# A hybrid attention block: the first MLP product of two row tiles moved into the attention of the last tile

**Trace summary.** How to read it: one execution, slowest core, us unless ns; L and a number is a source line. 1 busy time by engine, 2 the same in 40 slices (tenths; PEclk the granted TensorE clock), 3 DMA queues, 4 the chain that set the end, 5 groups by cost and what they waited for, 6 DMA issues and landing times.

```text
span 2157.0 us, 50593 instructions; the slowest of 8 cores (2139.4 to 2157.0 us)
## 1 busy us (share of the span) xinstructions
PE 1942.9 (90%) x18327; PEld 1138.3 (53%) x18534; DVE 752.2 (35%) x1582; ACT 1327.9 (62%) x1896; POOL 361.2 (17%) x416
## 2 busy tenths in 40 slices
PE   4777987899999989899988998997988989999998
PEld 2444664466666656555655555554555434444443
DVE  5656655655555645001131215123100721011111
ACT  3444763477777767798899888885898221212131
POOL 8212210111011110001100111010000312222221
PEclk9999998999999999999999999997799989999999
DMA  6776874577757685834443445256321552020201
GB/s 146 209 214 171 204 198 137 141 197 187 185 142 175 164 184 140 220 115 125 125 140 111 126 123 163 84 124 169 95 85 43 153 199 79 20 79 20 78 1 59
DMA packets 150633, 287.42 MB, mean 133 GB/s; under 512 B 45084, under 2 KB 93111, under 8 KB 147192
## 3 DMA queue, kind: packets, MB, share of 16 engines
q1 hardware_dynamic: 140386, 253.70, 40.9%
q0 software_dynamic: 8800, 29.84, 8.7%
q10 hardware_dynamic: 1206, 0.63, 0.2%
HBM read 239.83 MB, written 82.51 MB: 149 GB/s over the span
## 4 chain that ended last, share of the span: by engine, by line
PE 66%; ACT 16%; issue 6%; DMA 5%; DVE 5%; SPq 1%; ACTq 0%; POOL 0%; DVEq 0%; another core or an unknown queue 0%; POOLq 0%
PE yb L1065 19%; ACT PT L1474 14%; PE sp L1198 14%; PE oa L1221 7%; PE sp L1065 6%; PE sp L1267 5%; PE oa L1065 3%; PE oa L1267 3%; PE yb L1267 2%; PE yb L1244 2%; DMA KTf<-kfst_k 1%; DMA KT<-KR 1%; DMA X<-x1t 1%; PE yb L1087 1%; DMA KTm<-kust 1%
## 5 line engine op out<-in xcount | busy, mean ns | idle before, releaser
L1474 ACT ACTIVATE PT<-sp 128x1024 bf16<-128x1024 f32 x960 | 934.8, 1022 | 181.9 <-PE sp L1198 164.8
L1198 PE MATMUL sp<-QQ,KT 96*128 96x512 bf16 (+12 forms) x3328 | 645.5, 303 | 79.5 <-ACT PT L1474 45.3
L1221 PEld LDWEIGHTS oa<-VV,PT 128*128 128x128 bf16 x7680 | 362.1, 98 | 194.0 <-issue 21.1
L1221 PE MATMUL oa<-VV,PT 128*128 128x65 bf16 x7680 | 398.1, 195 | 7.7 <-DVE rd L1677 7.0
L1198 PEld LDWEIGHTS sp<-QQ,KT 96*128 96x128 bf16 (+1 forms) x3328 | 226.6, 98 | 190.8 <-issue 128.7
L1065 PE MATMUL yb<-h2T,wG 128*128 128x512 bf16 x573 | 141.1, 382 | 4.8 <-DMA h2T<-HOS 3.1
L1880 POOL TENSOR_TENSOR mgT<-mtmp 128x512 bf16<-128x512 f32 x32 | 40.5, 1266 | 497.0 <-DVE mtmp L1698 497.0
L1845 POOL COPY hTo<-hT 128x256 bf16<-128x256 bf16 x64 | 58.8, 939 | 356.8 <-DVE hT L1340 325.6
L1486 ACT ACTIVATE rl<-sp 128x512 bf16<-128x512 f32 x80 | 47.6, 597 | 106.4 <-PE sp L1065 100.8
L1065 PE MATMUL yb<-wfv,hT 128*128 128x512 bf16 x406 | 103.1, 397 | 10.6 <-DVE qmst L1340 3.7
L1677 DVE RECIPROCAL rd<-oa 128x4 f32<-128x4 f32 x64 | 11.5, 179 | 287.2 <-PE oa L1221 287.1
(11 more groups left out here) (346 smaller groups left out, 2476.1 us busy)
## 6 DMA issues: line engine op xcount, KB each, us to landing
xt<-xb SPq DMA_DIRECT2D x64, 512.0 KB, 6.4
VV<-Vm SPq DMA_DIRECT2D x40, 520.0 KB, 5.2
VV<-Vf SPq DMA_DIRECT2D x40, 520.0 KB, 4.4
KT<-KTm SPq DMA_DIRECT2D x80, 256.0 KB
KT<-KTf SPq DMA_DIRECT2D x80, 256.0 KB
KT<-KR SPq DMA_DIRECT2D x80, 128.0 KB
Vf<-vst SPq DMA_DIRECT2D x16, 520.0 KB, 5.1
Vm<-vmst SPq DMA_DIRECT2D x16, 520.0 KB, 6.7
```

Source lines behind the costliest of these rows:

```text
L1198: i = e.matmul(SP[sp][:, off:off + N], lhsT=KT[0:dk, n % NKV, (kb % 16) * 128:(kb % 16 + 1) * 128], rhs=QQ[0:dk, u % NQ, c0:c0 + N], start ...
L1221: i = e.matmul(OA[a][:, s * 65:(s + 1) * 65], lhsT=p128, rhs=VV[:, n // 2 % NVV, vo:vo + 65], start=new, stop=(last and blocks == 1))
L1474: i = e.activation(out=dst, in_=src, func=AF.Exp, scale=float(96 ** -0.5) if pr < 4 else 0.125)
```

**Timings so far.**

- time, median of 3 runs: 2162.47 us
- the profiled execution: its time, span of its slowest core: 2158.55 us, 2157.0 us
- TensorE matmuls (PE) busy: 1942.9 us, 90%
- ScalarE (ACT) busy: 1327.9 us, 62%
- VectorE (DVE) busy: 752.2 us, 35%
- GpSimd (POOL) busy: 361.2 us, 17%
- DMA, mean over the span: 133 GB/s, 287.42 MB
- exponentials, line 1474, 128x1024: 960, 1022 ns each

**Reference program.**

```python
h = rms_norm(x, ln_pre_mix)
c_q, c_kv, k_r, fq, fk, fv, f_logit, ga, gb = split(h @ w_in + b_in)
# mixer A: latent attention, 8 heads of 64+32 (rotary part shared), values of 64
o_mla = causal_attention(q_mla, k_mla, v_mla, 96 ** -0.5)
# mixer B: forgetting attention, 8 heads of 64, logit bias F_t - F_s
o_fox = causal_attention(q_fox, k_fox, v_fox, 64 ** -0.5, cumsum(log_sigmoid(f_logit)))
merged = sigmoid(ga) * (o_mla @ w_o_mla) + sigmoid(gb) * (o_fox @ w_o_fox)
x = x + rms_norm(merged @ w_out, ln_post_mix)
h2 = rms_norm(x, ln_pre_mlp)
m = square(relu(h2 @ w_ff1)) @ w_ff2          # 1024 -> 4096 -> 1024
out = x + rms_norm(m, ln_post_mlp)            # x is (2, 8192, 1024) float32
```

**Change tried.** The gates of tiles 3, 2, 1 are all made first and go through DRAM; only tile 0's stay on the core. `FF1` of tiles 0 and 1 is mixed into the y steps of tiles 1 and 2 in the last tile's attention: ReLU on VectorE, square on GpSimd into a small ring, stored to DRAM two blocks at a time (`a_st`). After the attention `FF1` of tile 2 runs beside tile 3's part; then `FF2` of tiles 2, 0, 1 (the latter two load their activations back, `a_ld`, one 128-row part as soon as the tile before has used it), then `FF1` and `FF2` of tile 3. The filler is now spread to the attention's end (before: over its first seven eighths). The transposed MLP input has one staging buffer in place of two, and the first-product weights load earlier.

```diff
+LAST = (2, 0, 1, 3)
     def gate(j, oc):
...
-        if j == 3:
-            P.on("sp", 1000, "sg_st", oc)
+        if j:
+            P.on("sp", 1000, "sg_st", j, oc)
...
+    def FF1_out(j, oc):
+        y(1750, "FF1", j, oc)
+        P.on("dve", 250, "FF1_ev", j, oc)
+        P.on("pool", 1000, "sq", j, oc)
+        if oc % 2:
+            P.on("sp", 1200, "a_st", j, oc // 2)
+    def mixed(a, b):
+
+        total = [sum(c for c, _ in x) for x in (a, b)]
+        spent, at, out = [0.0, 0.0], [0, 0], []
+        while at[0] < len(a) or at[1] < len(b):
+            i = 0 if at[1] == len(b) or at[0] < len(a) and spent[0] * total[1] <= spent[1] * total[0] else 1
+            step = (a, b)[i][at[i]]
+            out.append(step)
+            spent[i] += step[0]
+            at[i] += 1
+        return out
+    loads = [pool_now("wout_ld", i) for i in range(8)] + [pool_now("ff1_ld", i) for i in range(4)]
+    for j in (3, 2, 1):
+        for oc in range(8):
+            ps.append((3.5, lambda j=j, oc=oc: gate(j, oc)))
+            if oc % 2:
+                ps.append((0.0, loads.pop(0)))
     ps += ot_steps(0)
...
+    first = post_steps(0)
+    ps += first[:16] + [(0.0, pool_now("ff1_ld", 4 + i)) for i in range(4)] + ot_steps(1) + first[16:]
     ps.append((0.0, lambda: P.on("sp", 0, "h2_ld", 0)))
+    for j in (1, 2):
+        steps = post_steps(j)
+        steps = steps[:10] + (ot_steps(2) if j == 1 else []) + steps[10:]
+        head = 6 if j == 1 else 0
+        ps += steps[:head]
+        ps += mixed([(1.75, lambda j=j, oc=oc: FF1_out(j - 1, oc)) for oc in range(32)], steps[head:])
+        ps.append((0.0, lambda j=j: P.on("sp", 0, "h2_ld", j)))
...
-    merge(xs3[:n_p * 7], ps, end=0.97)
-    for _, step in xs3[n_p * 7:]:
-        step()
+    merge(xs3, ps, end=1.0)
...
-    sf_ = [(1.75, lambda oc=oc: with_banks([2, 3, 4, 5], cnt_f, lambda: FF1(0, oc, "pool" if oc % 4 == 3 else "dve"))) for oc in range(32)]
+    sf_ = [(1.75, lambda oc=oc: with_banks([2, 3, 4, 5], cnt_f, lambda: FF1(2, oc, "pool" if oc % 4 == 3 else "dve"))) for oc in range(32)]
...
-    for j in range(4):
-        if j:
+    P.on("sp", 0, "h2_ld", 3)
+    for j in LAST:
+        if j == 3:
             for oc in range(32):
                 FF1(j, oc, "pool" if oc % 2 else "dve")
...
+            if j in (2, 0):
+                P.on("sp", 0, "a_ld", LAST[LAST.index(j) + 1], t)
...
                 elif name == "h2_ld":
                     j, = ix
-                    sp.wait_ge(*done("H2_st", j, 2))
                     sp.wait_ge(*done("H2_st", j, 3))
-                    sp.wait_ge(*done("gate", 2, 7, 1))
+                    sp.wait_ge(*done("gate", 0, 7, 1))
                     if j:
                         sp.wait_ge(*done("FF1", j - 1, 31))
...
+                elif name == "a_st":
+                    j, u = ix
+                    for oc in (2 * u, 2 * u + 1):
+                        sp.wait_ge(*done("sq", j, oc))
+                    e.dma_start(out=A[j].rearrange("p (t k c) -> p t k c", t=4, k=32)[:, :, 2 * u:2 * u + 2, :], in_=ast[:, u % 2]).then_inc(*signal(*task))
+                elif name == "a_ld":
+                    j, t = ix
+                    for u in (14, 15):
+                        sp.wait_ge(*done("a_st", j, u))
+                    sp.wait_ge(*done("FF2", LAST[LAST.index(j) - 1], t, 1))
+                    if 4 * j + t:
+                        sp.wait_ge(*done("a_ld", *prev4(j, t, 1)))
+                    e.dma_start(out=aT[:, t].rearrange("p k c -> p (k c)"), in_=A[j][:, t * 4096:(t + 1) * 4096]).then_inc(*signal(*task))
```

More of the change, by code:

```diff
@@ L36 @@
     "kr_st": lambda p: 0, "kfx_st": lambda p: p % 2, "qfx_st": lambda q: 0, "qf_st": lambda k, m: m % 2, "qm_st": lambda k, t: 0,
-    "sg_st": lambda oc: oc % 2, "kt_ld": lambda n: n % NKV, "vv_ld": lambda n: n % NVV, "q_ld": lambda n: n % NQ,
+    "sg_st": lambda j, oc: oc % 2, "kt_ld": lambda n: n % NKV, "vv_ld": lambda n: n % NVV, "q_ld": lambda n: n % NQ,
     "o_st": lambda v: v % 2, "ot_ld": lambda j, m: m,
-    "sg_ld": lambda oc: oc % 2, "xo_ld": lambda j, t: 0, "x1_st": lambda j, t: t % 2, "h2_ld": lambda j: 0, "H2_st": lambda j, t: t % 2,
+    "sg_ld": lambda j, oc: oc % 2, "xo_ld": lambda j, t: 0, "x1_st": lambda j, t: t % 2, "h2_ld": lambda j: 0, "H2_st": lambda j, t: 0,
     "w2_ld": lambda kc: kc // 8, "x1_ld": lambda j, t: t % 2, "out_st": lambda j, t: t % 2, "rope_ld": lambda k: k % 2,
     "wfk_ld": lambda m: m, "wfq_ld": lambda m: 0, "wg_ld": lambda g: g // 4, "wo_ld": lambda i: i // 4, "wout_ld": lambda kc: 0,
-    "ff1_ld": lambda kc: 0, "ff2_cast": lambda i: 0, "tab_st": lambda k: 0, "ho_st": lambda k: 0, "ho_ld": lambda j: 0,
+    "ff1_ld": lambda kc: 0, "ff2_cast": lambda i: 0, "tab_st": lambda k: 0, "ho_st": lambda k: 0, "ho_ld": lambda j: 0, "a_st": lambda j, u: u % 2, "a_ld": lambda j, t: 0,
 }
@@ L48 @@
     "setup_pool": ("identf", "onesm", "vones", "pads", "ones_rows", "ropetab"), "setup_dve": ("consts", "posf", "rope0", "colb_ev", "gbcA_ev"), "sines": ("sin0", "sin_tab"),
-    "emptied": ("tr_ev", "kproj_ev", "krotT_ev", "ukproj_ev", "uvproj_ev", "qfox_ev", "qfull_ev", "qT_ev", "h2T_ev"),
+    "emptied": ("tr_ev", "kproj_ev", "krotT_ev", "ukproj_ev", "uvproj_ev", "qfox_ev", "qfull_ev", "qT_ev", "h2T_ev", "FF1_ev"),
     "log_forget": ("flog_a", "flog_b"), "latents": ("ckn", "cqn"), "forget_split": ("fcum_ev", "fT_ev"), "forget_mm": ("fcum", "fT"),
@@ L68 @@
       "kf_st": 128, "ku_st": 128, "vf_st": 520, "vm_st": 520, "kr_st": 32, "kfx_st": 24, "qfx_st": 24, "qf_st": 128, "qm_st": 192, "sg_st": 512, "ho_st": 1024,
-      "ho_ld": 1024, "tab_st": 256, "rope_ld": 256, "ropeo_ld": 256, "ones_st": 200, "kt_ld": 384, "vv_ld": 520, "q_ld": 96, "o_st": 256,
+      "ho_ld": 1024, "a_st": 256, "a_ld": 1024, "tab_st": 256, "rope_ld": 256, "ropeo_ld": 256, "ones_st": 200, "kt_ld": 384, "vv_ld": 520, "q_ld": 96, "o_st": 256,
       "ot_ld": 512, "sg_ld": 512, "gbcB_ld": 1024, "xo_ld": 512, "x1_st": 512, "H2_st": 256, "h2_ld": 1024, "gbcC_ld": 512, "w2_ld": 256, "x1_ld": 512, "out_st": 512}
@@ L94, in on @@
             cost = 513 if eng == "dve" else 1060
+        elif name == "FF1_ev" and eng == "dve":
+            cost = 800
         elif name == "y_add":
@@ L599, in gate @@
             P.on("act", 250, "gate_ev", j, oc, mixer)
-        if j == 3:
-            P.on("sp", 1000, "sg_st", oc)
-        if oc == 7 and j != 2:
-            P.on("sp", 0, "ho_ld", (j + 1) % 4)
+        if j:
+            P.on("sp", 1000, "sg_st", j, oc)
+            if oc == 7:
+                P.on("sp", 0, "ho_ld", j - 1)
     def Yp(j, oc):
@@ L608, in Yp @@
             P.on("dve", 250, "Y_ev", j, oc, mixer)
-        if j == 3 and oc + 2 < 8:
-            P.on("sp", 1000, "sg_ld", oc + 2)
+        if j and oc + 2 < 8:
+            P.on("sp", 1000, "sg_ld", j, oc + 2)
         P.on("pool", 1000, "mg", j, oc)
@@ L638, in post_steps @@
     def post_steps(j):
-        if j < 3:
+        if j:
+            out = [(0.0, lambda oc=oc: P.on("sp", 0, "sg_ld", j, oc)) for oc in range(2)]
+            out += [(1.9, lambda oc=oc: Yp(j, oc)) for oc in range(8)]
+        else:
             out = [x for oc in range(8) for x in ((3.5, lambda oc=oc: gate(j, oc)), (1.9, lambda oc=oc: Yp(j, oc)))]
-        else:
-            out = [(0.0, lambda oc=oc: P.on("sp", 0, "sg_ld", oc)) for oc in range(2)]
-            out += [(1.9, lambda oc=oc: Yp(j, oc)) for oc in range(8)]
         for t in range(4):
@@ L649, in post_steps @@
         return out
-    ps = [(0.0, lambda: P.on("sp", 0, "ho_ld", 3))] + [(3.5, lambda oc=oc: gate(3, oc)) for oc in range(8)]
-    for i in range(8):
-        ps.insert(2 + 2 * i if i < 4 else 6 + i, (0.0, pool_now("wout_ld", i)))
-    ps += ot_steps(0)
[L655 to L664, removed]
@@ new lines, in make_plan @@
+    ps = [(0.0, lambda: P.on("sp", 0, "ho_ld", 3))]
+    loads = [pool_now("wout_ld", i) for i in range(8)] + [pool_now("ff1_ld", i) for i in range(4)]
[4 more added lines that the diff above has]
+                ps.append((0.0, loads.pop(0)))
+    ps += ot_steps(0)
+    first = post_steps(0)
+    ps += first[:16] + [(0.0, pool_now("ff1_ld", 4 + i)) for i in range(4)] + ot_steps(1) + first[16:]
+    ps.append((0.0, lambda: P.on("sp", 0, "h2_ld", 0)))
@@ L666, in make_plan @@
+    for j in (1, 2):
[5 more added lines that the diff above has]
+        ps.append((0.0, lambda j=j: P.on("sp", 0, "h2_ld", j)))
     ot3 = ot_steps(3)
     xs3 = x_steps(3)
-    n_p = len(xs3) // 8
-    merge(xs3[:n_p * 7], ps, end=0.97)
-    for _, step in xs3[n_p * 7:]:
-        step()
+    merge(xs3, ps, end=1.0)
@@ L696, in make_plan @@
         P.on("sp", 0, "w2_ld", kc)
-    for j in range(4):
-        if j:
+    P.on("sp", 0, "h2_ld", 3)
+    for j in LAST:
+        if j == 3:
             for oc in range(32):
                 FF1(j, oc, "pool" if oc % 2 else "dve")
-        if j + 1 < 4:
-            P.on("sp", 0, "h2_ld", j + 1)
         P.on("sp", 0, "x1_ld", j, 0)
```

(98 more changed lines are left out.)

**Forecast.** TensorE and ScalarE were taken to limit the last tile's attention in turns, TensorE alone the MLP after it. 2162 us, less 111 off the end, plus 30 of attention growth, gave about 2080 us, range 2050 to 2125.

**Outcome.** Change in run time: -0.5%.

The kernel after takes 2154.26 us (median of all 20 runs), the kernel before 2165.02 us in the same rounds: ratio 0.995, 95% interval 0.9926 to 0.9974, about 11 us less.

A forecast was written before the change was run, and what follows sets the result against it.

The forecast's parts named there:

- 111 us leave the end: MLP after the attention: 64 first products of eight matmuls move into the attention, taking 111 us off the end.
- About 80 us of them meet free TensorE time in the attention: Last tile's attention: of the 111 us moved in, together about 80 fall into free TensorE time.
- 48 us of free time in the 160 us before the attention's end: Attention's last 160 us: exponentials are the limit, leaving TensorE some 48 us free for the products.
- the prediction's own rate of 0.3: Attention from 1550 us on: TensorE free for 0.3 of the stretch, about 15 of 50 us.
- 20 us around 1100 to 1200 us: Attention around 1100 to 1200 us: about 20 us of free TensorE time for the moved products.
- The stall behind the 20.70 us store gives time back: Attention, behind the 20.70 us store: some of that stall counts as free TensorE time, within the 80 us together.
- The attention grows by 30 us: Last tile's attention: grows by about 30 us, including a few us of idle at its end.
- ScalarE gets nothing new: Attention: ScalarE gets no new work, since VectorE does the ReLU and GpSimd the square.
- The way to the other side: Key loads' queue: extra 24 MB blocks issues, five stalls add 100 us, about 2180 us; slower given 0.05.

The follow-up runs named there:

- the thinned kernel: Kernel after with the moved first products of tiles 0 and 1 cut to one of eight blocks, order kept: 2124.5 us, ratio 0.9811 to the kernel before.

**Why the prediction was wrong.**

The forecast was 2080 us with a range of 2050 to 2125, from 2162 - 111 + 30; the kernel takes 2154.26 us, 11 us less than before where 82 were forecast. The step that failed is the price of the moved products in the attention, put at about 30 us of their 111. The runs show 73 us: with the products and all that goes with them left out and the plan made anew, the kernel took 2079.54 us, 0.9615 of the kernel before, against 0.995 with them. The free TensorE time that was counted on lay in part where no product was ready yet, and in part where no product was left. A second cause was not in the sum: the change let a burst of weight loads stall the attention, which costs 16 to 27 us.

- *111 us leave the end.* Right. From the start of the last exponential to the end of the kernel it was 494.6 us and is 384.2. The second products of the tiles whose activations come back show no wait: TensorE is busy 49.7 of 50 us from 1900 to 2100.
- *About 80 us of them meet free TensorE time in the attention.* This is the step that failed. At a price of 73 us the products found about 38 us, half of what was counted. Why it is half is worked out from traces in the next three points; no run moved the products to other places.
- *48 us of free time in the 160 us before the attention's end.* No run speaks against the rate (52 exponentials at 0.67 us fill 35 of 50 us); the use was wrong. The last product's store is issued at 1697.4 us, and the last 68 us, 1700 to 1768, have no filler: from 1700 to 1750 ScalarE works 46.39 of 50 us, and TensorE is recorded for 41.22. By the prediction's own rate of 0.3 that leaves some 20 us unused, which is an estimate.
- *20 us around 1100 to 1200 us.* Not reachable: no product can start before tile 0 is normalised, stored and loaded back, and the first one starts at 1365.5 us. The stretch of tile 0's norms only moved, to about 1250 to 1350, where TensorE was recorded for 42.37 and 43.63 of 50 us. Of the free time of before only what lay after this point could be filled.
- *The stall behind the 20.70 us store gives time back.* It moved as well. The last four weight loads now go out at 1220 us instead of 1432, before any product is ready; with these four cut to an eighth of their columns the kernel took 2137.92 us (ratio 0.9864, 19 us less, 11.7 by the trace). The change neither removed that burst nor made products available under it.
- *The attention grows by 30 us.* It grew by 96 as a mean over the cores (last short exponential at 1753.4 us instead of 1657.8): 74 with the products (against 1679.0 without them), and 21 without any product.
- *Those 21 us were not in the sum at all.* Most of them are the burst. All gates first leaves GpSimd without the merges that had spaced the first four loads of first-product weights, so 4 MB were issued within 2.2 us. Between 900 and 950 us TensorE was recorded for 30.20 us against 45.38 on the same core before, and ScalarE for 18.15 against 46.15. With the loads spaced again and nothing else changed, the kernel took 2130.19 us (ratio 0.9826, 27 us less; the attention ended 16.5 us earlier); the same burst put into the kernel before cost 18 us (ratio 1.0083; the attention ended 17 us later). The diff showed the earlier loads, and the sum gave them no price. What the other few us are, the gates sent through DRAM for one, no run separates.
- *ScalarE gets nothing new.* True of its instructions, but it was slowed: where TensorE is full it works 249 of 350 us against 302 without the products.
- *The way to the other side, blocked issues in the shared queue, five stalls of 20 us and 2180 us.* The mechanism came, not the size and not the cause. What filled the DMA engines were weight loads; a 22 us key load and a 30 us gate store beside them are the two links.

That the kernel became faster, as forecast, is a narrow thing: 110 us off the end against 96 in the attention. What stays open is how the 38 us that the products did find divide among single holes, and by how much both weight bursts together would shorten the kernel: with both taken away one trace shows the attention ending 29.7 us earlier, as the two savings add up to, but the two times that can be compared, 2118.63 and 2132.27 us, lie too far apart to say.

**What to carry to other kernels.**

Count free time of an engine only where the moved work can be ready: after its inputs, and before the point where the planned filler runs out; here no product could use a hole before 1365.5 us. When work that stood between prefetches on an issuing engine is moved away, the prefetches lose their pace, so give each of them a wait of its own; here that was worth more (16 to 27 us) than the whole measured gain (11 us). And to price a piece of work, leave it out of the plan and make the order anew; thinning it in a frozen order can leave waits that the work had covered. Here the first gave 73 us and the second 30, though the thinned kernel also kept the work around the products, so not all of the difference need be the order's.

**What was not expected of the hardware.**

Much of the time that ScalarE lost in the first burst came through a DRAM store: 512 KB that land in 4.0 us as a median took 30.25 us beside the weight loads, and with two buffers and a fixed order of ScalarE's instructions this held it for 25.6 us in three waits (4.1 us in two with the loads spaced). The granted clock of TensorE, which lies between its levels of 1.2 and 2.4 GHz as a mean of the window, also fell in the burst: it was 0.85 from 900 to 950 us, where TensorE had been recorded for 30.20 of 50 us, and 0.97 in that window on the same core with the loads spaced. With the burst put into the kernel before it was 0.77, and still 0.75 in the next 50 us, where TensorE was recorded for 48.88 us again: there a part of the burst's price is paid after the loads have landed.
